# Forgetting attention: the product of probabilities and values of heads 1 to 5 in three passes of rounded parts

### What is the reference?

```
def fox_attend(q, k, v, c_q, c_k, pos_q, pos_k):
    s = jnp.einsum('bqhd,bkhd->bhqk', q, k).astype(jnp.float32) * (HEAD_DIM ** -0.5)
    s = s + jnp.swapaxes(c_q, 1, 2)[..., :, None] - jnp.swapaxes(c_k, 1, 2)[..., None, :]
    s = jnp.where(pos_k[None, :] <= pos_q[:, None], s, -jnp.inf)
    p = jax.nn.softmax(s, axis=-1)
    return jnp.einsum('bhqk,bkhd->bqhd', p.astype(v.dtype), v)
```

### What was edited?

For heads 1 to 5 and key tiles 0 to 14 the values product is made of rounded parts: values high times probabilities high, values low times probabilities high (64 output rows only), and values high times probabilities low. ScalarE takes each exponential twice, once into plain float32 and once rounded, for the columns concerned; GpSimd subtracts the two for the low part. For each head ScalarE rounds the values and GpSimd makes their low part (15 tiles of 64 columns). Tile 15, the sample tiles and the whole of head 0 stay as they were. The values of the tiles concerned are loaded into buffers of their own, and some DMA semaphores are shared to make room for the new ones. GpSimd's scan scales take their places among the new work.

```diff
+SPLIT_KB = 15
+def split_columns(n):
+    h, unit = n // HU, HEAD_UNITS[n % HU]
+    return sum(w for kb, _, w, _ in unit if kb < SPLIT_KB) if h else 0
+SPLIT_UNITS = [n for n in range(NUNITS) if split_columns(n)]
+SPLIT_AT = {n: i for i, n in enumerate(SPLIT_UNITS)}
+V_HIGH_AT = {h * HU + 1: h for h in range(1, FH)}
+RR_AT = {13 + HU * c: c for c in range(3)}
...
@@ head_load
+        if h:
+            sp.dma_start(v_raw[i][:, :, :], v_heads[h][:, 0:SPLIT_KB, :]).then_inc(v_in[i], 16)
+        k0 = SPLIT_KB if h else 0
+        sp.dma_start(rows_of[:, k0:SEQ // P, 0:HD], v_heads[h][:, k0:, :]).then_inc(v_in[i], 16)
...
@@ GpSimd
+        def values_low(h):
+            i = h % 2
+            if h == 2:
+                pool.wait_ge(pv, HU)
+                cp.step(g.memset(raw_view(v_high[i][:, 0:SPLIT_KB, HD:2 * HD]), 1.0))
+            pool.wait_ge(v_hi, h)
+            g.tensor_tensor(v_low[i][:, :, :], v_raw[i][:, :, :], raw_view(v_high[i][:, 0:SPLIT_KB, 0:HD]), ALU.subtract).then_inc(v_lo, 1)
+        def probs_low(n):
+            w, m = split_columns(n), n % NP_RING
+            pool.wait_ge(p_done, n + 1)
+            g.tensor_tensor(probs_lo[:, m, 0:w], probs[:, m, 0:w], raw_view(probs_hi[:, m, 0:w]), ALU.subtract).then_inc(p_lo, 1)
+        for n in range(HU, NUNITS):
+            if n in V_HIGH_AT:
+                values_low(V_HIGH_AT[n])
+            if n in SPLIT_AT:
+                probs_low(n)
+            if n in RR_AT:
+                scan_scales(RR_AT[n])
...
@@ TensorE, values(n)
             pe.wait_ge(p_done, n + 1)
+            if h and n % HU == 1:
+                pe.wait_ge(v_hi, h)
+                pe.wait_ge(v_lo, h)
+            if n in SPLIT_AT:
+                pe.wait_ge(p_lo, SPLIT_AT[n] + 1)
...
-                mm = pe.matmul(bank(o_bank(h))[:, q0:q0 + w], vS[i][:, kb, :], probs[:, n % NP_RING, a:a + w], start=first, stop=last)
+                if h and kb < SPLIT_KB:
+                    pe.matmul(out[:, q0:q0 + w], v_high[i][:, kb, :], probs_hi[:, m, a:a + w], start=first, stop=False)
+                    pe.matmul(out[0:HD, q0:q0 + w], v_low[i][:, kb, :], probs_hi[:, m, a:a + w], start=False, stop=False)
+                    mm = pe.matmul(out[:, q0:q0 + w], v_high[i][:, kb, :], probs_lo[:, m, a:a + w], start=False, stop=last)
+                else:
+                    mm = pe.matmul(out[:, q0:q0 + w], vS[i][:, kb, :], probs[:, m, a:a + w], start=first, stop=last)
...
@@ ScalarE, exps(n)
-            a.activation(probs[:, n % NP_RING, 0:w], bank(S_BANK[n % 2])[:, 0:w], ACT.Exp).then_inc(p_done, 1)
+            ins = a.activation(probs[:, n % NP_RING, 0:w], bank(S_BANK[n % 2])[:, 0:w], ACT.Exp)
+            if n in SPLIT_AT:
+                w = split_columns(n)
+                ins = a.activation(probs_hi[:, n % NP_RING, 0:w], bank(S_BANK[n % 2])[:, 0:w], ACT.Exp)
+            ins.then_inc(p_done, 1)
+            if n in V_HIGH_AT:
+                h = V_HIGH_AT[n]
+                i = h % 2
+                act.wait_ge(*values_in(h))
+                a.activation(v_high[i][:, 0:SPLIT_KB, 0:HD], v_raw[i][:, :, :], ACT.Copy).then_inc(v_hi, 1)
```

More of the change, by code:

```diff
@@ L326, in build @@
     assert 2 * KCOLS * 4 + KB * 2 * HD * 4 <= query0
-    kA, kBt, vS, qA, qB, qC = [], [], [], [], [], []
+    kA, kBt, vS, v_high, qA, qB, qC = [], [], [], [], [], [], []
     for i, (region, off) in enumerate((set0, set1)):
@@ L330, in build @@
         vS.append(put(f"v{i}", region, off + KCOLS * 4, [P, KB, 2 * HD]))
+        v_high.append(put(f"v_high{i}", region, off + KCOLS * 4, [P, KB, 2 * HD], F32R))
         kBt.append(put(f"kB{i}", "wx", (KCOLS * 4 + KB * 2 * HD * 4, key1)[i], [P, KCOLS], F32R))
@@ L336, in build @@
     probs = put("probs", "wk", 0, [P, NP_RING, 512])
+    probs_hi, probs_lo = (put(n, "wk", (i + 1) * NP_RING * 2048, [P, NP_RING, 512], F32R) for i, n in enumerate(("probs_hi", "probs_lo")))
+    at = KCOLS * 4 + KB * 2 * HD * 4
+    v_raw = [put(f"v_raw{i}", "hT", at + i * SPLIT_KB * HD * 4, [P, SPLIT_KB, HD]) for i in range(2)]
+    v_low = [put(f"v_low{i}", "hT", at + i * SPLIT_KB * HD * 4, [P, SPLIT_KB, HD], F32R) for i in range(2)]
     RR, HR = 3, 3
@@ L405, in build @@
     norm_rows_tr, norm_cols_done = sem("norm_rows_transposed"), sem("norm_columns_done")
-    norm_in, late_in, consts_in, conv_hist_in, pool_hist_in = (sem("norm_and_late_consts_in"), sem("scan_consts_in"), sem("consts_in"),
-                                                              sem("conv_history_in"), sem("pool_history_in"))
+    norm_in, late_in, consts_in, conv_hist_in = (sem("norm_and_late_consts_in"), sem("pool_history_and_scan_consts_in"), sem("consts_in"),
+                                                 sem("conv_history_in"))
     x_in = [sem(f"x_rows{i}_in") for i in range(3)]
@@ L424, in build @@
     ck_in, ckv_out = [sem(f"cache_k{i}_in") for i in range(2)], sem("cache_k_stored")
-    ends_kept, ends_out = sem("ends_kept"), sem("ends_stored")
+    ends_kept = sem("ends_kept")
     c_mm, c_sum, c_tr, c_neg, c_rows, c_out = (sem("c_products"), sem("c_summed"), sem("c_transposed"), sem("c_negated"),
                                                sem("c_split"), sem("c_stored"))
-    lf_in, logf_out = sem("cache_logf_in"), sem("logf_stored")
+    lf_in = sem("cache_logf_in")
     sets_clear = sem("head_sets_cleared")
@@ L433, in build @@
     s_mm, p_done, pv = sem("scores"), sem("probs_done"), sem("values")
+    p_lo, v_hi, v_lo = sem("probs_low"), sem("values_high"), sem("values_low")
     o_copied, o_done = sem("o_copied"), sem("o_done")
@@ L452, in build @@
     d_mm, d_add, zf_full = sem("down"), sem("down_added"), sem("final_rows")
-    mom4, rstd4, n4, n4g, n4b, n4b8, y_out = sem("moments4"), sem("rstd4"), sem("normed4"), sem("scaled4"), sem("rows4"), sem("own8_rows4"), sem("y_stored")
+    mom4, rstd4, n4, n4g, n4b, n4b8, y_out = sem("moments4"), sem("rstd4"), sem("normed4"), sem("scaled4"), sem("rows4"), sem("own8_rows4"), sem("y_logf_and_ends_stored")
     n3_act = sem("normed3_act")
@@ L585, in head_load, with values_in @@
             sp.wait_ge(pv, (h - 1) * HU)
-        sp.dma_start(vS[i][:, 0:SEQ // P, 0:HD], v_heads[h]).then_inc(v_in[i], 16)
-        sp.dma_start(vS[i][:, SEQ // P:KB - 1, 0:HD],
+        rows_of = vS[i]
+        if h:
+            sp.dma_start(v_raw[i][:, :, :], v_heads[h][:, 0:SPLIT_KB, :]).then_inc(v_in[i], 16)
+        k0 = SPLIT_KB if h else 0
+        sp.dma_start(rows_of[:, k0:SEQ // P, 0:HD], v_heads[h][:, k0:, :]).then_inc(v_in[i], 16)
+        sp.dma_start(rows_of[:, SEQ // P:KB - 1, 0:HD],
                      t["cache_v"][:, own].rearrange("(i p) c -> p i c", p=P)).then_inc(v_in[i], 16)
-        sp.dma_start(vS[i][0:DEC, KB - 1, 0:HD], v_sample[:, h]).then_inc(v_in[i], 16)
+        sp.dma_start(rows_of[0:DEC, KB - 1, 0:HD], v_sample[:, h]).then_inc(v_in[i], 16)
+    def values_in(h):
+        return v_in[h % 2], 16 * (4 * (h // 2 + 1) - (1 if h % 2 == 0 else 0))
     def wait_v_stores(sp):
@@ L675, in _ @@
                         sp.wait_ge(st_done, OWN)
-                        sp.dma_start(uTs[:, :, 0:PHIST], t["state_pool"]).then_inc(pool_hist_in, 16)
+                        sp.dma_start(uTs[:, :, 0:PHIST], t["state_pool"]).then_inc(late_in, 16)
                     if (kind, i) == ("ko", 2):
@@ L688, in _ @@
         sp.wait_ge(gates_done, SLABS)
-        sp.dma_start(t["out_logf"], lf[:, 14:16, :]).then_inc(logf_out, 16)
-        sp.dma_start(t["out_slogf"], lf[0:DEC, KB - 1, :]).then_inc(logf_out, 16)
+        sp.dma_start(t["out_logf"], lf[:, 14:16, :]).then_inc(y_out, 16)
+        sp.dma_start(t["out_slogf"], lf[0:DEC, KB - 1, :]).then_inc(y_out, 16)
         sp.wait_ge(full, len(GROUPS))
@@ L714, in _ @@
                 for dst, src in zip(("out_conv", "out_sconv", "out_pool", "out_spool"), ends_parts()):
-                    sp.dma_start(t[dst], src).then_inc(ends_out, 16)
+                    sp.dma_start(t[dst], src).then_inc(y_out, 16)
             if u == N_OUT + 8:
@@ L724, in _ @@
         sp.dma_start(t["out_y"][SLAB:OUTW], xb[0:OWN8, 2, :]).then_inc(y_out, 16)
-        sp.wait_ge(y_out, 64)
+        sp.wait_ge(y_out, 16 * 10)
         sp.wait_ge(ko_out, 48)
         sp.wait_ge(vraw_out, 48)
-        sp.wait_ge(logf_out, 32)
-        sp.wait_ge(ends_out, 64)
         sp.wait_ge(sto_out, 32)
@@ L769, in values_set @@
             cp.step(g.memset(raw_view(kA[i][:, KUSED:KCOLS]), 0.0))
-            cp.step(g.memset(vS[i][:, :, HD:2 * HD], 1.0))
+            if i:
+                cp.step(g.memset(raw_view(v_high[i][:, 0:SPLIT_KB, HD:2 * HD]), 1.0))
+            cp.step(g.memset(vS[i][:, SPLIT_KB if i else 0:, HD:2 * HD], 1.0))
             g.memset(vS[i][DEC:P, KB - 1, 0:HD], 0.0).then_inc(sets_clear, 1)
@@ L795, in _, with scan_scales @@
             g.tensor_copy(to, src).then_inc(ends_kept, 1)
-        for c in range(len(CHUNK)):
+        def scan_scales(c):
             r = CHUNK[c][0]
@@ L1021, in values @@
             if n % HU == 0:
```

(11 more changed lines are left out.)

### What does the profiler show before the change?

The page is one execution under the profiler, slowest core; times in us unless marked ns, Lnnn a source line. Parts: engine busy times, 40 slices in busy tenths (PEclk is TensorE's granted clock), DMA queues, the critical chain, the costliest instruction groups (busy, mean ns, idle before and its releaser), DMA issues.

```text
span 719.2 us, 12421 instructions; the slowest of 8 cores (714.7 to 719.2 us)
## 1 busy us (share of the span) xinstructions
PE 694.6 (97%) x5095; PEld 664.2 (92%) x5095; DVE 460.2 (64%) x938; ACT 275.5 (38%) x444; POOL 32.8 (5%) x55
## 2 busy tenths in 40 slices
PE   7999999999999999999999999999999999999993
PEld 4899999999999999998888988889799999999993
DVE  5798666767675864347568776776655555554435
ACT  3655151525252525234344334543643333333320
POOL 1000000000000000020210000000000000000003
PEclk9999999999999999999999999999999999999997
DMA  8862222212123102425888658835247555555401
GB/s 222 225 203 85 80 69 63 78 54 69 52 68 101 56 12 76 117 63 171 174 172 160 127 117 190 230 125 199 87 156 258 176 176 176 178 180 178 169 1 61
DMA packets 67576, 92.64 MB, mean 129 GB/s; under 512 B 34400, under 2 KB 57208, under 8 KB 61632
## 3 DMA queue, kind: packets, MB, share of 16 engines
q1 hardware_dynamic: 65248, 84.69, 41.8%
q10 hardware_dynamic: 2272, 7.16, 3.2%
HBM read 76.72 MB, written 13.15 MB: 125 GB/s over the span
## 4 chain that ended last, share of the span: by engine, by line
PE 87%; DVE 7%; DMA 2%; ACT 2%; issue 1%; POOL 0%; POOLq 0%; SPq 0%; ACTq 0%; DVEq 0%
PE psum L865 22%; PE psum L866 22%; PE psum L867 22%; PE psum L1030 6%; PE psum L1011 2%; PE psum L825 2%; PE psum L1012 1%; PE psum L946 1%; DVE cv L1649 1%; PE psum L912 1%; PE psum L929 1%; DVE cv L1648 1%; DMA xb<-in_x_win 1%; PE psum L1152 1%; DMA w_raw<-in_w_ch 1%
## 5 line engine op out<-in xcount | busy, mean ns | idle before, releaser
L1998 DVE TENSOR_TENSOR s_lo<-s_raw,s_hi 128x2048 fp32r<-128x2048 f32 x37 | 84.8, 2292 | 73.1 <-ACT s_hi L1506 72.9
L1506 ACT ACTIVATE s_hi<-s_raw 128x2048 fp32r<-128x2048 f32 x35 | 67.0, 1915 | 112.3 <-PE psum L867 112.3
L865 PE MATMUL psum<-h_hi,s_hi 128*128 128x264 f32 x352 | 100.9, 287 | 0.0
L866 PE MATMUL psum<-h_lo,s_hi 128*128 128x264 f32 x352 | 100.8, 286 | 0.0
L867 PE MATMUL psum<-h_hi,s_lo 128*128 128x264 f32 x352 | 100.3, 285 | 0.0
L865 PE MATMUL psum<-hT_hi,wx_hi 128*128 128x256 f32 (+1 forms) x320 | 94.1, 294 | 1.7 <-DVE hT_lo L1798 1.1
L867 PE MATMUL psum<-hT_hi,wx_lo 128*128 128x256 f32 (+1 forms) x320 | 91.9, 287 | 0.0
L866 PE MATMUL psum<-hT_lo,wx_hi 128*128 128x256 f32 (+1 forms) x320 | 91.9, 287 | 0.0
L865 PE MATMUL psum<-hT_hi,wk_hi 128*128 128x256 f32 (+2 forms) x248 | 74.3, 300 | 0.7 <-DVE wk_lo L1614 0.7
L867 PE MATMUL psum<-hT_hi,wk_lo 128*128 128x256 f32 (+2 forms) x248 | 72.5, 292 | 0.0
L866 PE MATMUL psum<-hT_lo,wk_hi 128*128 128x256 f32 (+2 forms) x248 | 72.5, 292 | 0.0
(11 more groups left out here) (294 smaller groups left out, 1539.5 us busy)
## 6 DMA issues: line engine op xcount, KB each, us to landing
s_raw<-in_w_stream SPq DMA_DIRECT2D x37, 1024.0 KB, 4.9
xb<-in_x_win ACTq DMA_DIRECT2D x13, 512.0 KB, 3.6
w_raw<-in_w_ch SPq DMA_DIRECT2D x10, 512.0 KB, 4.1
kB<-k_hi_ch SPq DMA_DIRECT2D x6, 592.0 KB
kA<-k_hi_ch SPq DMA_DIRECT2D x6, 592.0 KB, 6.7
kA<-k_lo_ch SPq DMA_DIRECT2D x6, 592.0 KB, 8.9
v_heads<-v_stage SPq DMA_DIRECT2D x16, 192.0 KB, 2.3
k_hi_ch<-kst_hi SPq DMA_DIRECT2D x8, 384.0 KB, 2.6
```

What stands on the lines that cost most here:

```text
L865: pe.matmul(out, lhs[0], rhs[0], start=first, stop=False)
L866: pe.matmul(out, lhs[0], rhs[1], start=False, stop=False)
L1506: a.activation(s_hi[u % HR][:, :, :], s_raw[u % RR][:, :, :], ACT.Copy).then_inc(s_hi_done, 1)
L1998: v.tensor_tensor(s_lo[u % HR][:, :, :], s_raw[u % RR][:, :, :], raw_view(s_hi[u % HR][:, :, :]), ALU.subtract).then_inc(s_lo_done, 1)
```

### How long did it take before?

| | before |
|---|---|
| median of 3 runs | 721.09 us (719.71 to 721.34) |
| the profiled execution: its own time | 721.03 us |
| its span, slowest core | 719.2 us |
| TensorE busy (matmul) | 694.6 us, 97% |
| VectorE busy | 460.2 us, 64% |
| ScalarE busy | 275.5 us, 38% |
| GpSimd busy | 32.8 us, 5% |
| chain that ended last | PE 87%, DVE 7%, DMA 2%, ACT 2% |
| granted TensorE clock, core 0 | 0.991 of full speed |

### What was predicted before the run?

TensorE was taken to bound the attention: -1.5 us in heads 1 to 4, +2.6 in head 5, perhaps another one or two from VectorE, net +1 to +3, low end likelier; 722.3 us, range 716.5 to 728.5.

### Faster or slower?

New time over old: 1.0359, so slower.

The changed kernel took 747.29 us (median of 10 runs) where the kernel before took 721.65 us beside it: ratio 1.0359, 95% interval 1.0344 to 1.0373, some 26 us slower. Its profiled execution took 748.16 us, with a span of 746.4 us.

The account below looks back on a forecast made before the run.

Parts of the forecast that it names:

- The step that failed: In the attention, VectorE's two-input operations might hold up GpSimd, adding another microsecond or two.
- the premise that TensorE alone bounds the attention: In the attention TensorE hardly idles, so what it gains or waits for counts in full.
- The gain of the passes: Heads 1 to 5: 75 products at 0.08 us less each, 6 us less in all, 1.2 per head.
- a delay of GpSimd's start: GpSimd begins only after both exponentials of the diagonal unit and the values' rounding, 2.1 us behind that unit's scores.
- GpSimd's own lateness: In head 5, 15.1 us from the diagonal scores to the last product in place of about 12.5, so +2.6 us.
- The strongest way to the other side: GpSimd keeps up, the three-deep lag hides its latency, only the tail is lost: 716.5 us; faster overall got 0.29.

### Why the prediction missed

The forecast was 722.3 us, within 716.5 to 728.5, slower by about a microsecond; it measured 747.3. The direction was right and the main cause was taken for a side term.

**The main cause.** GpSimd's subtractions read two inputs from SBUF, and so do many operations of VectorE; where they overlap, one stands still until the other ends. A VectorE addition of 530 columns went from 0.70 to 2.73 us, a product of 16 columns from 0.16 to 1.25, while one with an input in PSUM stayed at 0.54. VectorE has 13 to 14 us of work in each 17 us of heads 1 to 3, part of it the maxima for which TensorE waits; these waits came to 11.2 us, against 2.5 before. With the same subtractions put into the kernel before, on scratch data and with nobody waiting for them, the kernel took 1.0246 times as long, 17.8 us more. With GpSimd just as busy but only writing, it took 728.7 us, and with its subtractions cut to 8 columns 720.7 us, as long as the kernel before.

**The step that failed** is "if its two-input operations hold up GpSimd, another microsecond or two comes on top", said of VectorE. The collision was seen, from one side only: it was priced as a delay of GpSimd, and what counts in heads 1 to 3 is the delay of VectorE. With it failed the premise that TensorE alone bounds the attention. Heads 1 to 5 took 97.3 us on core 0 with a GpSimd that only writes and 115.6 with one that subtracts, 18.3 us more (15.5 to 20.2 over the eight cores, mean 18.0): 14.2 in heads 1 to 3, where VectorE is late, and 3.9 in head 5, where VectorE's work on the output weights (2292 ns alone, 3241 in the changed kernel) makes GpSimd late. The last head had been forecast 2.6 us longer and became 8.5 us longer.

**The gain of the passes, forecast as 6 us, came out smaller in the heads.** A product of 256 columns costs 0.44 us plain, and three rounded passes follow each other every 0.12 us, as taken. But with one exponential, and GpSimd's work all but gone, heads 1 to 5 got 3.8 us shorter on core 0, not 6. Heads 2, 3 and 5 gained 1.0 to 1.1 us each, near the 1.2 forecast. Head 4 gained only 0.17: TensorE waited 0.8 us there for the next head's keys, which a DMA brings and for which it had not waited on this core before. Head 1 gained 0.6, and why not more stays open. The whole kernel, in its one run, was 4.9 to 6.5 us faster, so the size of the gain is not settled.

**The second exponential was priced only as a delay of GpSimd's start.** It also holds the PSUM bank that the scores need: in the last head the scores waited 0.17 and 0.42 us for it, and leaving it out shortened that head from 13.74 to 12.37 us.

**GpSimd's own lateness was about right in size.** The forecast had it cost 2.6 us in the last head. With memsets of the same length that head was 4.6 us longer than before, and 1.9 us of that was memsets held up by VectorE's rounding copies, which leaves 2.7 if all of it counted. Against the kernel with the subtractions cut to 8 columns, the memsets cost 7.4 us over heads 1 to 5. Some 2.6 us of these are waits of TensorE for scan steps of VectorE that had to wait for their scales, which GpSimd makes; the changed kernel has at most 0.3 us of such waits.

**The clock was left out.** After idle times of 2 to 4 us TensorE ran at half clock; 17 us stretches of the changed kernel show a mean of 0.71 to 0.90. Keeping the clock at 1.00 with idle matmuls brought about 4 us in one run, and 5.0 and 6.4 us in heads 1 to 3 on two cores of another, so of the 26 us that is the smaller part.

**The strongest way to the other side**, 716.5 us with GpSimd keeping up, was not what GpSimd can do: the kernel came to 716.8 us only with GpSimd and the second exponential all but out of it.

In sum, on core 0, over heads 1 to 5: 92.2 - 3.8 (passes) + 1.5 (second exponential) + 7.4 (GpSimd late) + 18.3 (GpSimd reading SBUF beside VectorE) = 115.6 us. These are the steps from one kernel to the next, each with the ones before it in place, so that they add up by construction; the clock's cost is inside them. On the slowest core, which makes the time, the heads took 119.3 us.

### What carries over to other kernels?

Before work moves to an idle GpSimd, list what VectorE does at the same time: each of its operations with two SBUF inputs can wait for a whole GpSimd instruction that reads SBUF, however small it is itself. The price is then not GpSimd's time but the lateness of whoever waits for VectorE, and the 5% for which GpSimd was busy before say nothing of it. Where an operand of VectorE can stay in PSUM, the operation is out of the collision.

### What did the runs show of the hardware that was not expected?

- VectorE and GpSimd take turns by whole instructions: products of 16 columns took 1.25 and 1.19 us in place of 0.17, each about one subtraction of 512 columns (1.28 us).
- A GpSimd memset, which reads nothing, left VectorE's two-input operations alone (0.70 us for 530 columns) but was itself held up by VectorE's rounding copy of 2048 columns: 1.16 in place of 0.20 us. The Trainium skill, page "SBUF — State Buffer", section "Who interferes with whom", has a GpSimd instruction that only writes leave two-input operations alone, and lets casts contend with GpSimd when they run in a two-port mode; the runs agree, with 0.70 us for the one and 1.16 for the other, though none shows by itself in which mode the copy ran.
- A TensorE clock kept at 1.00 through the waits brought nothing where another engine set the pace: on core 4 the last head took 21.85 us with it and 21.84 without, where the mean clock from 475 to 495 us was 0.69. Heads 2 and 3 of the same core got 2.6 and 3.2 us shorter.
